# Two interleaved diffusion layers on eight cores: the order of the last twelve modulation units and of a norm around the sample's transform, and which PSUM banks hold statistics and sums

**Profiler page.** One profiled execution on the slowest core, in us unless ns is written; L12 is line 12 of the kernel. 1 busy time (PEld: TensorE's weight loads), 2 busy tenths in 40 slices (PEclk: granted clock), 3 DMA queues, 4 the chain that ended last, 5 costly groups with the idle time before them and its releaser, 6 DMA issues.

```text
span 1380.7 us, 22051 instructions; the slowest of 8 cores (1359.7 to 1380.7 us)
## 1 busy us (share of the span) xinstructions
PE 1255.7 (91%) x7418; PEld 614.0 (44%) x7418; DVE 530.9 (38%) x946; ACT 582.3 (42%) x1070; POOL 146.2 (11%) x265
## 2 busy tenths in 40 slices
PE   1478989999999989999988999998999999999995
PEld 0144425444444445555544554463433444444442
DVE  0358662552120056220084242374656631207203
ACT  1377555661112257112267654674545314324121
POOL 1000600001110100110100000110111000101100
PEclk9979959999999999999999999999999999999998
DMA  9884754348894645893754553545766254866991
GB/s 176 228 159 140 116 100 126 59 81 144 141 153 81 111 71 90 143 149 64 117 115 95 120 121 64 93 73 82 125 112 116 47 76 78 137 106 102 169 232 62
DMA packets 48971, 157.86 MB, mean 114 GB/s; under 512 B 5953, under 2 KB 12129, under 8 KB 48610
## 3 DMA queue, kind: packets, MB, share of 16 engines
q0 software_dynamic: 34752, 124.17, 54.3%
q1 hardware_dynamic: 14114, 32.28, 7.3%
HBM read 265.91 MB, written 14.68 MB: 203 GB/s over the span
## 4 chain that ended last, share of the span: by engine, by line
PE 78%; DVE 6%; issue 6%; DMA 5%; ACT 4%; SPq 0%; DVEq 0%; ACTq 0%; POOL 0%; POOLq 0%
PE ps L446 34%; PE ps L485 18%; PE ps L510 7%; PE ps L628 4%; DMA Xp<-xT_p 3%; DVE tn L1306 2%; PE ps L645 2%; PE ps L581 2%; PE ps L404 2%; PE ps L414 1%; PE ps L393 1%; DMA w<-adaW 1%; ACT rst L907 1%; PE ps L727 1%; PE ps L599 1%
## 5 line engine op out<-in xcount | busy, mean ns | idle before, releaser
L446 PE MATMUL ps<-hT_p,w 128*128 128x512 bf16 x1408 | 320.9, 381 | 0.5 <-DVE sg L1359 0.5
L446 PEld LDWEIGHTS ps<-hT_p,w 128*128 128x128 bf16 x1408 | 132.0, 98 | 163.2 <-issue 15.7
L967 ACT ACTIVATE sq<-ps 128x512 bf16<-128x512 f32 x112 | 64.0, 572 | 255.0 <-PE ps L485 205.2
L446 PE MATMUL ps<-hT_s,w 128*128 128x512 bf16 (+1 forms) x880 | 167.5, 347 | 3.1 <-ACT hT_s L937 3.1
L485 PE MATMUL ps<-act_p,wd 128*128 128x512 bf16 x704 | 157.2, 379 | 0.0
L988 ACT ACTIVATE sg<-ps 128x512 f32<-128x512 f32 (+1 forms) x110 | 61.5, 559 | 213.7 <-PE ps L446 212.6
L446 PEld LDWEIGHTS ps<-hT_s,w 128*128 128x128 bf16 x880 | 86.8, 99 | 78.2 <-issue 7.5
L485 PEld LDWEIGHTS ps<-act_p,wd 128*128 128x128 bf16 x704 | 68.6, 98 | 82.1
L1368 DVE TENSOR_TENSOR act_s<-sg,ps 128x512 bf16<-128x512 f32 (+1 forms) x66 | 40.2, 609 | 126.0 <-PE ps L446 125.7
L1178 ACT ACTIVATE pT_s<-ps 128x512 bf16<-128x512 f32 x112 | 63.3, 597 | 59.3 <-DVE ps L1616 36.7
L1715 POOL DMA_DIRECT2D w<-guW x66 | 34.9, 530 | 447.2 <-PE ps L446 151.5
(11 more groups left out here) (161 smaller groups left out, 1694.9 us busy)
## 6 DMA issues: line engine op xcount, KB each, us to landing
w<-guW POOLq DMA_DIRECT2D x77, 512.0 KB, 6.6
w<-adaW POOLq DMA_DIRECT2D x48, 512.0 KB, 9.0
wd<-dW POOLq DMA_DIRECT2D x28, 704.0 KB, 8.4
stage<-xtok_s SPq DMA_DIRECT2D x16, 512.0 KB, 9.9
w<-qkW POOLq DMA_DIRECT2D x16, 512.0 KB, 5.7
bm<-BM POOLq DMA_DIRECT2D x16, 384.0 KB, 8.9
wx<-guW POOLq DMA_DIRECT2D x11, 512.0 KB, 13.8
Xp<-xT_p SPq DMA_DIRECT2D x8, 512.0 KB, 29.0
```

The source lines that it names most:

```text
L446: m = pe.matmul(b[:, 0:w], lhsT=wt[:, half, dc], rhs=hT_t[g, blk][:, dc], start=dc == 0, stop=dc == 7)
L967: act.activation(out=t, in_=psum.tile(n)[:, 0:w], func=AF.Square).then_inc(*SQ.up(x))
```

**Old kernel.**

| | us |
|---|---|
| median of 3 runs | 1377.46 (1374.65 to 1404.12) |
| the profiled execution's own time | 1382.31 |
| its span on the slowest core | 1380.7 |
| spans of the eight cores | 1359.7 to 1380.7 |
| TensorE busy | 1255.7 (91%) |
| ScalarE busy | 582.3 (42%) |
| VectorE busy | 530.9 (38%) |
| GpSimd busy | 146.2 (11%) |

**Task.**

```python
D_MODEL = 1024; BATCH = 32; SEQ = 256; DEPTH = 2; DEC_BATCH = 2; DEC_SEQ = 2048; PAST_LEN = 512

def _rmsnorm(x, g):
    xf = x.astype(jnp.float32)
    y = xf * lax.rsqrt(jnp.mean(xf * xf, axis=-1, keepdims=True) + EPS)
    return (y * g.astype(jnp.float32)).astype(x.dtype)

def _modulation(cond, w, b):
    m = jax.nn.silu(cond) @ w + b
    return jnp.split(m[:, None, :], 6, axis=-1)

def _fourier_mix(h, w_out):
    b, s, d = h.shape
    hg = h.astype(jnp.float32).reshape(b, s, N_FOURIER_GROUPS, FOURIER_GROUP)
    f = jnp.fft.fft2(hg, axes=(1, 3)).real
    return f.reshape(b, s, d).astype(h.dtype) @ w_out

def reference(...):
    xp, xs = x_prompt, x_sample
    for i in range(DEPTH):
        g = norm_g[i]
        sh_mp, sc_mp, gt_mp, sh_fp, sc_fp, gt_fp = _modulation(c_ctx[None, :], ada_w[i], ada_b[i])
        sh_ms, sc_ms, gt_ms, sh_fs, sc_fs, gt_fs = _modulation(c, ada_w[i], ada_b[i])
        hp = _rmsnorm(xp, g[0]) * (1.0 + sc_mp) + sh_mp
        hs = _rmsnorm(xs, g[0]) * (1.0 + sc_ms) + sh_ms
        # layer 0: _fourier_mix(hp), _fourier_mix(hs)
        # layer 1: q, k, v; dense attention of the prompt (hp), windowed attention plus cached
        #          context of the sample (hs); output projection
        ...
        xp = xp + gt_mp * _rmsnorm(mp, g[1])
        xs = xs + gt_ms * _rmsnorm(ms, g[1])
        fp = _rmsnorm(xp, g[2]) * (1.0 + sc_fp) + sh_fp
        fs = _rmsnorm(xs, g[2]) * (1.0 + sc_fs) + sh_fs
        xp = xp + gt_fp * _rmsnorm(_swiglu(fp, ...), g[3])
        xs = xs + gt_fs * _rmsnorm(_swiglu(fs, ...), g[3])
```

**Change tried.**

- In `dft_s`, the steps of a modulation unit and of the norm np0 ran in between the groups: a unit at every second group, a step of the norm at every group from the third on. Now only the norm runs there, at every second group of the first 24 (12 steps). The twelve units of `ml0` stand in one block behind the transform, with five more steps of the norm between the last of them; the rest of the norm runs in `channel`. GpSimd's program is as before here: it asks for four units' weights, then for one more behind each pair of the table products `CA_s`.
- The sums of squares ahead of a stage (`pre_ring`) were in bank `st` for both blocks, but in p.f and s.1. Now the second block's are in `ot`.
- In the prompt's attention the sums of a unit were all in `ot`. Now they are in bank 7, and from the eighth unit on in banks 6 and 7 by turns.
- The sample's attention begins three groups later under the network p.1.
- At the start GpSimd waits for the seventh of the prompt's eight chunks before it asks for the fifth and later weight tiles.

```diff
@@ pre_ring
-            if nxt == "p.f":
-                return ot if blk else st
-            return sc if nxt == "s.1" else st
+            if nxt == "s.1":
+                return sc
+            return ot if blk else st
...
+        UNITS_P = [("p", seq, hp) for vb in range(4) for seq in range(4) for hp in (2 * vb, 2 * vb + 1)]
+
+        def bank_p(x):
+
+            i = UNITS_P.index(x)
+            return banks[6] if i >= 7 and i % 2 else banks[7]
...
-        def start_steps(ml0, np0):
+        def transform_step(np0):
+
             count = [0]
 
             def step():
-                if count[0] % 2 == 0:
-                    next(ml0, None)
-                if count[0] >= 2:
+                if count[0] % 2 == 0 and count[0] < 24:
                     next(np0, None)
                 count[0] += 1
             return step
@@ TensorE, weigh of attend_p
-                    b = open_in(ot, x)
+                    b = bank_p(x)
+                    i = UNITS_P.index(x)
+                    if i == 0:
+                        pe.wait_ge(*LNV.of(("s.a", "pre", 0)))
+                    elif i == 7:
+                        pe.wait_ge(*LNV.of(("s.a", "pre", 1)))
+                    else:
+                        pe.wait_ge(*OO.of(UNITS_P[i - 1 if i < 7 else i - 2]))
@@ TensorE (VectorE alike; ScalarE with five steps of np0 alone)
             ml0 = mods(mod_units(0, 1))
             np0 = norm("p.0")
-            dft_s(start_steps(ml0, np0))
-            for _ in ml0:
-                pass
+            dft_s(transform_step(np0))
+            for i, _ in enumerate(ml0):
+                if i > 6:
+                    next(np0, None)
             channel(lambda: next(np0, None))
@@ all engines
-            bg5 = attend_s()
+            bg5 = chain(nothing(3), attend_s())
             ffn_up("p.1", lambda: next(bg5, None))
@@ ScalarE, VectorE, attend_p
-   ... ot.tile(x)[:, 256:512] / ot.tile(x)[:, 0:256] ...
+   ... bank_p(x)[:, 256:512] / bank_p(x)[:, 0:256] ...
@@ GpSimd, attend_s
-                for _ in range(13):
+                for _ in range(12):
                     yield
@@ GpSimd, start
+            pool.wait_ge(*L_XP[6].of(6))
             for _ in m00:
                 pass
```

More of the change, by code:

```diff
@@ L1132, in recip @@
                     act.wait_ge(*MM.of(("pv",) + x))
-                    act.activation(out=t, in_=ot.tile(x)[:, 256:512], func=AF.Ln).then_inc(*LNR.up(x))
+                    act.activation(out=t, in_=bank_p(x)[:, 256:512], func=AF.Ln).then_inc(*LNR.up(x))
                     act.wait_ge(*LNR.of(x))
@@ L1199, in act_program @@
             np0 = norm("p.0")
-            dft_s(start_steps(iter(()), np0))
+            dft_s(transform_step(np0))
+            for _ in range(7, 12):
+                next(np0, None)
             channel(lambda: next(np0, None))
@@ L1562, in finish @@
                     dve.wait_ge(*REC.of(x))
-                    dve.tensor_tensor(out=qT_p[:, hp, seq * 256:(seq + 1) * 256], in0=ot.tile(x)[:, 0:256], in1=rec_p.tile(x),
+                    dve.tensor_tensor(out=qT_p[:, hp, seq * 256:(seq + 1) * 256], in0=bank_p(x)[:, 0:256], in1=rec_p.tile(x),
                                       op=ALU.mult).then_inc(*OO.up(x))
-                    ot.ended(x, OO, x)
                     rec_p.ended(x, OO, x)
```

**After the run.** The kernel now needs 0.53% more time.

The changed kernel takes 1383.9 us (median of 7 runs) beside 1375.41 us for the kernel before in the same comparison: a ratio of 1.0053, 95% interval 1.003 to 1.0077. It is slower by about 7 us. Forecast were 1365 us: the time lies inside the stated range, on the other side of the kernel before. Medians are over all executions; ratios leave out those slowed by a lower granted clock on a die, which hits any kernel (here one of the seven after, at 1527.46 us).

The account below looks back on a forecast made before the run. TensorE was taken to bound the kernel nearly everywhere. The terms, 1377.5 + 11 - 10.4 - 4 - 4.4 - 5, gave 1365 us, range 1346 to 1386, with 0.82 for within 2%.

Parts of the forecast that it names:

- eight weights could not be fetched ahead: Sample's transform: the last eight modulation weights can be asked for only when the first four units free their slots, behind it.
- the block would last 31 us: Behind the sample's transform: issues spread over 21.2 us plus 9.3 us for one landing, about 31 us with TensorE nearly idle.
- what the transform won would go back: Sample's transform: the 26 us won there are lost again in the block of about 31 us behind it.
- the transform would win 26 us: Sample's transform, before from 148.6 to 211.3 us: 32 groups of about 1.05 us make some 36.5 us, 26 us won.
- the clock fell because of the 3.48 us wait for the one statistics bank: Sample's transform: 3.48 us wait for rst at 176.5, granted clock 0.5 from then to 210; own banks and half the norm's rate remove the wait.
- slow products behind the block would cost 6 us: Channel products (10.99 us) and what follows begin on a slow clock behind the block: 6 us lost.
- the start would win 5 us: Start: weights 5 to 8 no longer delay the prompt's chunks and land later, ahead of their use at 64.9: 5 us won.
- the rest would win 18.8 us: Other four rst waits 10.4 us, attention's waits for the one output bank 4, wait for ck 4.4, covered by three more groups.
- 11 forecast: Sample's transform, the block and the slow products behind it together: net 11 us lost.
- a way to 1384 us: Strongest opposite case: block's loads share DMA with the sample's 3.2 MB, last 40 us; half clock for 33 us behind costs 16.

**Why the prediction was wrong.**

A win was forecast and a loss measured. The main cause is the block of twelve modulation units behind the sample's transform. Eight of its twelve weight tiles can be asked for only when a slot of the four-slot ring comes free, which now happens behind the transform's last product. TensorE then waits for them, 32.6 us in eight waits on the slowest core, and the gap in its main products lasts 40.6 us on the mean of the cores where it was 1.4. The DMA engines were at 0.09 of their time during the transform and full (1.00) in the block. With the units and the norm put back between the transform's groups, and everything else as changed, the kernel took 1350.4 us, 2.0% under the kernel before; with only this part changed it took 1404.0 us, 1.9% over it. Of what this part costs, 23.5 us go with the units and 7.2 us with the thinned norm (worked out below).

Point by point:

- **That eight weights could not be fetched ahead, that the block would last 31 us, and that what the transform won would go back.** The mechanism was right, the size was not: the gap grew by 39.2 us, 8 more than forecast. This is the step that failed most. The 31 us were the spread of the issues before the change (21.2 us) and one landing of 9.3 us. In the block the eight issues are spread over 27.2 us on the slowest core, since four of them wait for a slot, and the last tile lands 11.7 us after its issue. Behind both stand the DMA engines, which are full. The sum named the sample's 3.2 MB but gave them no time. The engines' own time would have come nearer: 3.1 us of all sixteen for one casting tile, eight tiles, and 10.1 us for the sample's rows, 35 us. With the sample's rows asked for behind the block it lasted 32.0 us and the kernel took 1375.0 us. The Trainium skill, "DMA: Bandwidth & Descriptors", section "Rules for kernel authors", says that DMAs of different issuing engines run on the same 16 engines and interleave; the trace agrees, with the engines' share at 1.00 and the first wait at 13.64 us with the sample's load beside it and 4.71 us without.

- **That the transform would win 26 us.** The 36.5 us forecast for it afterwards were right (35.4). The time before was read off the profile's slowest core, whose clock stayed at half from 177 to 210 us: 62.4 us there. On six of the eight cores the clock was at half for 6.8 us only and the transform took 51.2 us, so they won 15.8; the mean is 18.6, 7 less than forecast. The other cores' rows of the same execution show it. That execution also took 1382.31 us, 5 us more than the median from which the sum starts.

- **That the clock fell because of the 3.48 us wait for the one statistics bank, and would hold with own banks.** In the changed kernel it held, but not for that reason. With only the banks changed the wait is gone, and on all eight cores the clock still fell to half, on three of them for 13.7 us, after waits of 1.04 us and less. With the units and the dense norm out of the way TensorE has no gap in the transform and no core falls: granted clock 1.00 and TensorE busy 36.00 of 36 us on the slowest core. What exactly lets it fall, and why it comes back sooner on some cores than on others, is left open.

- **That slow products behind the block would cost 6 us.** The size was near (the channel products took 5.3 us more), by luck: the reason was mostly another. The granted clock was 0.52 in the block, and the first groups of four channel products took 1.87 and 1.14 us before they were at 1.03; that is about 1 us on the slowest core. On others the clock came back up to about 5 us after the first channel product, and the channel products took up to 1.2 us more in all than there. The rest goes with the norm that was moved here: its statistics sums on TensorE, and its work on VectorE, which was busy 14.59 of 16 us and let TensorE wait 1.8 us for banks. With the units back in the transform and the norm left at its thinned pace (a step at every second group), the channel products took 20 us instead of 10.7, and the stretch from the transform's start to the next network 93.5 us instead of 86.3. So of the 30.7 us between the changed kernel (117.0) and the one with both undone (86.3), 23.5 belong to the block and 7.2 to the thin norm, undone in this order. The Trainium skill, "TensorE: Matmul & The Clock Gate", section "HAM oscillation — how this bites in real kernels", describes products that run slow behind each wait for an operand's DMA; the trace agrees for the units' own products (a unit's sixteen take 0.57 us behind such a wait, 0.55 at full clock before the change) but they are so few that it costs little.

- **That the start would win 5 us.** It won 9.8 on the mean; the start's wait alone gave a ratio of 0.989 and a mean span 9.2 us shorter. TensorE's waits for the squares of the prompt's chunks fell from 29.4 to 17.8 us on the slowest cores, and the slowest chunk landed 27.8 us after its issue, where it had taken 39.8: the chunks came sooner than was credited.

- **That the rest would win 18.8 us (10.4 at the statistics bank, 4 in the prompt's attention, 4.4 at the cached keys).** It won 11.1. The banks did their part (8.7 us of it with the banks alone), but one wait for the statistics came back: in the attention's first steps ScalarE was no earlier, and TensorE waited 5.02 us for it where it had waited 3.0 for the bank and 0.9 for ScalarE. The wait for the cached keys moved from the first pair (4.42 us) to the second (3.34 us), since that pair's load is now asked for 20 us later, behind a slot of the weight ring.

The sum closes: 1365 us forecast, +15.5 for the stretch around the transform (26.5 measured, 11 forecast), +7.7 for the rest, -4.8 for the start, gives 1383.4; measured were 1383.9 us. The differences are means of the eight cores in one execution of each kernel, so a match within 1 us is partly chance.

The prediction also named a way to 1384 us, which is what was measured: a block of 40 us because the loads share the DMA, and half clock for 33 us behind it, costing 16. The first half came true (40.6 us). The second did not: the clock was back within about 5 us of the first channel product on every core. That the total fits is luck: what it puts too high behind the block (16 us, where the channel products and the projection took 5.9 more) is made up by the smaller wins in the transform (7 us less than forecast) and in the rest (8 less), against 5 us more at the start.

**What to carry to other kernels.**

Work that waits for weights through a ring can be moved into one block only if the ring can hold the block: otherwise count the tiles beyond the slots, take the time of one tile on full DMA engines, and add whatever else is asked for at the same moment. The same loads can pass unnoticed under a long stage (engines at 0.94, and TensorE waited for none of these tiles in the transform before) and cost their whole time in a block behind it. Small products between the groups of a long stage cost their own time (0.42 us a unit here), the same products alone in a block cost the time of their weights (3.3 us a unit). And when an event such as a fallen clock is read off the slowest core's profile, look at all cores before it is put into a sum.

**What the runs showed of the hardware that was not expected.**

With the banks alone changed, TensorE fell to half clock on all eight cores in the transform, though it was busy 8.77 of the 11 us before on core 3, with no wait longer than 1.04 us on any. It came back after 3.4 us on three cores, 6.8 on two and 13.7 on three. In the kernel before, two cores stayed at half clock for 34 us while TensorE was busy 32.67 of 33 us on one of them, and six came back after 6.8 us, in the same program and the same execution.

A casting load of 512 KB (1 MB of 4-byte source) took 3.1 us of all sixteen DMA engines, 3.3 us from unit to unit, while the uncast 3.28 MB took 10.1 us, 1.6 us for 512 KB. Here a tile that is cast thus cost about what its source would, twice its destination. Whether the cast itself, the source's bytes or the smaller packets (6.29 MB in 1728 against 3.28 MB in 288) make the difference, no run separates.
